# Head norms of the linear mixers and of gated linear attention: from 512 columns on 128 equal rows to 128 columns for four token blocks

**Profiler page.** How to read it: one execution, slowest core, us unless ns; L and a number is a source line. 1 busy time by engine, 2 the same in 40 slices (tenths; PEclk the granted TensorE clock), 3 DMA queues, 4 the chain that set the end, 5 groups by cost and what they waited for, 6 DMA issues and landing times. The chain is left out here.

```text
span 3136.6 us, 41494 instructions
## 1 busy us (share of the span) xinstructions
PE 2688.8 (86%) x14728; PEld 1976.9 (63%) x14728; DVE 1556.6 (50%) x2965; ACT 1020.9 (33%) x1613; POOL 795.0 (25%) x393
## 2 busy tenths in 40 slices
PE   3998779977898769958869889999997987789997
PEld 2776353335684533337766778878886865578886
DVE  6787652246776543356517654733638134441112
ACT  3646331117465231133127331112113332232222
POOL 0541031102440311102310222322323300334443
PEclk9999879988998879979989989999998988899999
DMA  7540048944620169734410112412423210122322
GB/s 250 217 144 30 14 166 340 351 140 144 226 82 9 41 271 355 256 122 154 161 74 1 41 73 82 154 68 74 161 76 119 94 64 1 64 84 93 107 84 77
DMA packets 99845, 397.25 MB, mean 127 GB/s; under 512 B 16968, under 2 KB 26600, under 8 KB 79344
## 3 DMA queue, kind: packets, MB, share of 16 engines
q1 hardware_dynamic: 70752, 302.49, 27.1%
q0 software_dynamic: 28800, 92.30, 7.8%
q10 hardware_dynamic: 144, 0.52, 0.0%
HBM read 489.11 MB, written 23.59 MB: 163 GB/s over the span
## 5 line engine op out<-in xcount | busy, mean ns | idle before, releaser
L399 POOL TENSOR_TENSOR 17_w_part<-weights_raw,17_w_part 128x2048 fp32r<-128x2048 f32 (+2 forms) x44 | 146.8, 3339 | 405.4 <-ACT 17_w_part L353 405.4
L2576 DVE TENSOR_TENSOR ffn_silu<-ffn_silu,PS 128x512 f32<-128x512 f32 x66 | 37.5, 596 | 414.0 <-ACT ffn_silu L2558 414.0
L2322 PE MATMUL PS<-one_weights_more,10_h_tokens 128*64 128x512 f32 (+1 forms) x1024 | 231.4, 604 | 2.6 <-DVE 10_h_tokens L2432 2.6
L239 PE MATMUL PS<-ffn_h_parts,17_w_part 128*128 128x512 f32 (+1 forms) x640 | 203.5, 338 | 8.6 <-DVE ffn_out_t L1826 7.8
L399 POOL TENSOR_TENSOR 31_w_part<-weights_raw,31_w_part 128x2048 fp32r<-128x2048 f32 (+2 forms) x36 | 149.8, 4162 | 212.8 <-ACT 31_w_part L353 212.8
L240 PE MATMUL PS<-ffn_h_parts,17_w_part 128*128 128x512 f32 (+1 forms) x640 | 202.4, 338 | 0.0
L399 POOL TENSOR_TENSOR 3_w_part<-weights_raw,3_w_part 128x1024 fp32r<-128x1024 f32 (+1 forms) x52 | 143.0, 2750 | 214.0 <-ACT 3_w_part L353 214.0
L2558 ACT ACTIVATE ffn_silu<-PS 128x512 f32<-128x512 f32 x66 | 32.4, 526 | 404.2 <-PE PS L244 378.4
L2322 PEld LDWEIGHTS PS<-one_weights_more,10_h_tokens 128*64 128x64 f32 x1024 | 78.2, 139 | 133.6 <-issue 129.8
L239 PE MATMUL PS<-one_mix_parts,3_w_part 128*128 128x512 f32 x352 | 142.5, 405 | 15.7 <-ACT 3_w_part L353 15.7
L240 PE MATMUL PS<-one_mix_parts,3_w_part 128*128 128x512 f32 x352 | 140.9, 400 | 0.0
(11 more groups left out here) (655 smaller groups left out, 6747.2 us busy)
## 6 DMA issues: line engine op xcount, KB each, us to landing
one_weights_more<-in_w_gu SPq DMA_DIRECT2D x128, 1024.0 KB
one_weights_more<-in_w_down SPq DMA_DIRECT2D x64, 1024.0 KB, 8.6
weights_raw<-in_f_gu SPq DMA_DIRECT2D x44, 1024.0 KB, 4.8
one_values<-in_w_ada POOLq DMA_DIRECT2D x32, 1024.0 KB
weights_raw<-in_w_proj SPq DMA_DIRECT2D x60, 512.0 KB, 3.4
ffn_shared<-in_w_ada POOLq DMA_DIRECT2D x24, 1024.0 KB, 6.9
weights_raw<-in_w_ada SPq DMA_DIRECT2D x32, 512.0 KB
two_ab_mod_w<-in_w_ada POOLq DMA_DIRECT2D x16, 1024.0 KB, 5.3
```

Source lines behind the costliest of these rows:

```text
L239: nc.tensor.matmul(out, w[0], x[1], start=(j == 0), stop=False)
L399: self.nc.gpsimd.tensor_tensor(self.part[:, u, 1], self.raw[:, u], self.part[:, u, 0].bitcast(F32), ALU.subtract).then_inc(self.count["spl ...
L2322: mm = nc.tensor.matmul(M.PS[rows(h), 2 + i % 2, :], h_[:, i % 2, k, rows(h)], weights(i, h, k * 2 * FE), start=(k == 0), stop=(k == KD - 1))
L2576: ins = nc.vector.tensor_tensor(sl[:, u, off:off + nt], sl[:, u, off:off + nt], M.PS[:, 4 * u + 2 + a, 0:nt], ALU.mult)
```

**Starting point.**

| | us |
|---|---|
| time, median of 3 runs | 3130.03 (3129.63 to 3134.49) |
| span of the profiled execution | 3136.6 |
| PE busy | 2688.8 (86%) |
| DVE busy | 1556.6 (50%) |
| ACT busy | 1020.9 (33%) |

**Reference program.**

```python
def head_norm(x):                     # per token and head of 64 features
    mu = jnp.mean(xf, axis=-1, keepdims=True)
    var = jnp.mean(jnp.square(xf - mu), axis=-1, keepdims=True)
    return ((xf - mu) * lax.rsqrt(var + LN_EPS)).astype(x.dtype)
...
    o_b = (head_norm(y_r).reshape(bsz, seq, MIX_RET) * jax.nn.silu(rg)).astype(h.dtype)
...
        h = num / jnp.maximum(jnp.abs(den), jnp.exp(-m_q))[..., None]
...
    h_t = jax.nn.sigmoid(heads(mo, N_HEADS_MLSTM).astype(jnp.float32)) * h_tilde
    o_c = head_norm(h_t).reshape(bsz, seq, MIX_MLSTM).astype(h.dtype)
```

```python
def gla_output(o, g, head_norm_w):
    o = rmsnorm(jnp.transpose(o, (0, 2, 1, 3)), head_norm_w)      # o * rsqrt(mean(o*o) + RMS_EPS) * w
    return (o * jax.nn.silu(g.reshape(B, T, H, dv).astype(jnp.float32))).reshape(B, T, H * dv)
```

**Patch.** Both norms take the sum of squares with a matmul that has 32 weight columns instead of 128, once for each block of 128 tokens, and put the four results on rows 32b to 32b+31 of 128 columns. Square root and reciprocal are taken of that tile, 128 x 128 for a chunk of the linear mixers (in each group of 32 rows, 16 belong to one head and 16 to the other) and 128 x 256 for two heads of GLA. A second set of four matmuls, with new constant matrices that pick row 32b (`L_ROW`, `J_ROW`, 512 columns more in each constant tensor), spreads the result to 128 rows x 512 columns in PSUM, where the product with the values reads it. In the linear mixers the floor of mLSTM is added by matmuls into the same sums instead of by DVE. In GLA the product with weight and gate is made ahead of the norm, and the norms of the first two heads move in between the later steps.

```diff
--- before.py
+++ after.py
@@ -83,14 +83,16 @@
 
 L_HEAD = NH_R * T
 L_UP = L_HEAD + P
-L_SELH = L_UP + P
+L_ROW = L_UP + P
+L_SELH = L_ROW + TT * P
 L_SELP = L_SELH + NH_M * P
 L_N = L_SELP + NH_M // 2 * P
 
 
 J_ROT, J_MASK, J_COS, J_SIN, J_RST = 0, P, 3 * P, 3 * P + T, 3 * P + 2 * T
 J_DFT = J_RST + TA
-J_N = J_DFT + 2 * P
+J_ROW = J_DFT + 2 * P
+J_N = J_ROW + TT * P
 FFN = 2816
 
 
@@ -1063,7 +1065,7 @@
 
 
 
-    s = take(M, "s_done p_done pv_done e_done z_done y_done mean cen sq var sd norm done step")
+    s = take(M, "s_done p_done pv_done e_done z_done y_done floor_sq mean cen sq var root inv spread done step")
     CHUNKS = (2, 3, 0, 1)
     PAIRS = len(CHUNKS) * TT
     half = PAIRS
@@ -1071,6 +1073,7 @@
         pb = ctx.enter_context(M.nc.sbuf_tensor(f"{M.blocks}_lin_p", [P, 4, T], F32))
         eb = ctx.enter_context(M.nc.sbuf_tensor(f"{M.blocks}_lin_e", [P, 4, T], F32))
         den = ctx.enter_context(M.nc.sbuf_tensor(f"{M.blocks}_lin_den", [P, 2, T], F32))
+        rn = ctx.enter_context(M.nc.sbuf_tensor(f"{M.blocks}_lin_root", [P, 4, P], F32))
         block = ctx.enter_context(nc.Block())
         heads = B.L[:, L_HEAD:L_HEAD + P]
 
@@ -1082,7 +1085,10 @@
             return n % 2 + 6 * (n // 2 % 2)
 
         def norm_bank(j):
-            return M.PS[:, 4 + j % 2, :]
+            return M.PS[:, (4, 5, 4, 0)[j], :]
+
+        def narrow(j):
+            return norm_bank(j)[:, 0:P]
 
         @block.tensor
         def _(pe):
@@ -1114,13 +1120,27 @@
 
             def mean(j):
                 pe.wait_ge(s["z_done"], j + 1)
-                if j >= 2:
-                    pe.wait_ge(s["sd"], j - 1)
+                if j == 2:
+                    pe.wait_ge(s["done"], 1)
                 nc.tensor.matmul(norm_bank(j), heads, B.Y[:, CHUNKS[j], :], start=True, stop=True).then_inc(s["mean"], 1)
 
             def var(j):
+                if j < 2:
+                    pe.wait_ge(s["floor_sq"], j + 1)
                 pe.wait_ge(s["sq"], j + 1)
-                nc.tensor.matmul(norm_bank(j), heads, eb[:, j, :], start=True, stop=True).then_inc(s["var"], 1)
+                terms = [eb[:, j, :], den[:, j, :]] if j < 2 else [eb[:, j, :]]
+                for n, x in enumerate(terms):
+                    for b in range(TT):
+                        mm = nc.tensor.matmul(narrow(j)[32 * b:32 * b + 32], heads[:, HD - 16:HD + 16],
+                                              x[:, b * P:(b + 1) * P], start=(n == 0), stop=(n == len(terms) - 1))
+                mm.then_inc(s["var"], 1)
+
+            def spread(j):
+                pe.wait_ge(s["inv"], j + 1)
+                for b in range(TT):
+                    mm = nc.tensor.matmul(norm_bank(j)[:, b * P:(b + 1) * P], B.L[:, L_ROW + b * P:L_ROW + (b + 1) * P],
+                                          rn[:, j, :], start=True, stop=True)
+                mm.then_inc(s["spread"], 1)
 
             scores(0)
             for p in range(PAIRS):
@@ -1131,8 +1151,12 @@
                     mean((5, 9, 12).index(p))
                 if p in (7, 11, 14):
                     var((7, 11, 14).index(p))
+                if p in (10, 14):
+                    spread((10, 14).index(p))
             mean(3)
+            spread(2)
             var(3)
+            spread(3)
 
         @block.vector
         def _(dve):
@@ -1169,15 +1193,14 @@
                 y = B.Y[:, CHUNKS[j], :]
                 nc.vector.tensor_tensor(y, y, norm_bank(j), ALU.subtract).then_inc(s["cen"], 1)
 
-            def add_floor(j):
-                dve.wait_ge(s["var"], j + 1)
-                nc.vector.tensor_tensor(den[:, j, :], norm_bank(j), den[:, j, :], ALU.add).then_inc(s["sd"], 1)
+            def inverse(j):
+                dve.wait_ge(s["root"], j + 1)
+                nc.vector.reciprocal(rn[:, j, :], rn[:, j, :]).then_inc(s["inv"], 1)
 
             def norm(j):
                 g = CHUNKS[j]
-                y, r = B.Y[:, g, :], den[:, j, :] if j < 2 else eb[:, j, :]
-                dve.wait_ge(s["norm"], j + 1)
-                step(nc.vector.reciprocal(r, r))
+                y, r = B.Y[:, g, :], norm_bank(j)
+                dve.wait_ge(s["spread"], j + 1)
                 if g >= 2:
                     nc.vector.tensor_tensor(B.mixT[:, 4 + g, :], y, r, ALU.mult).then_inc(s["done"], 1)
                 else:
@@ -1192,12 +1215,14 @@
                 if p in (7, 11, 14):
                     centre((7, 11, 14).index(p))
                 if p in (9, 13):
-                    add_floor((9, 13).index(p))
-                if p == 10:
+                    inverse((9, 13).index(p))
+                if p == 11:
                     norm(0)
             norm(1)
+            inverse(2)
             centre(3)
             norm(2)
+            inverse(3)
             norm(3)
 
         @block.scalar
@@ -1213,17 +1238,15 @@
 
                 if j < 2:
                     act.wait_ge(s["y_done"], j + 1)
-                    nc.scalar.activation(den[:, j, :], den[:, j, :], ACT.Square, scale=EPS ** 0.5)
+                    nc.scalar.activation(den[:, j, :], den[:, j, :], ACT.Square,
+                                         scale=EPS ** 0.5).then_inc(s["floor_sq"], 1)
                 act.wait_ge(s["cen"], j + 1)
                 nc.scalar.activation(eb[:, j, :], B.Y[:, CHUNKS[j], :], ACT.Square).then_inc(s["sq"], 1)
 
             def roots(j):
-                if j < 2:
-                    act.wait_ge(s["sd"], j + 1)
-                    nc.scalar.activation(den[:, j, :], den[:, j, :], ACT.Sqrt).then_inc(s["norm"], 1)
-                else:
-                    act.wait_ge(s["var"], j + 1)
-                    nc.scalar.activation(eb[:, j, :], norm_bank(j), ACT.Sqrt, bias=M.eps[:, 0:1]).then_inc(s["norm"], 1)
+                act.wait_ge(s["var"], j + 1)
+                nc.scalar.activation(rn[:, j, :], narrow(j), ACT.Sqrt,
+                                     bias=M.eps[:, 0:1] if j >= 2 else 0.0).then_inc(s["root"], 1)
 
             def copy(j):
                 act.wait_ge(s["pv_done"], TT * (j + 1))
@@ -3217,12 +3240,13 @@
 
 
 
-    s = take(M, "par att masked pv sq ssum sd rstd norm done")
+    s = take(M, "par att masked pv sq ssum sd rstd spread norm done")
     with ExitStack() as ctx:
         am = ctx.enter_context(M.nc.sbuf_tensor(f"{M.blocks}_gla_att", [P, 4, 2 * P], F32))
         hw = ctx.enter_context(M.nc.sbuf_tensor(f"{M.blocks}_gla_hw", [P, 2], F32))
         sq = ctx.enter_context(M.nc.sbuf_tensor(f"{M.blocks}_gla_sq", [P, 4, T], F32))
         nm = ctx.enter_context(M.nc.sbuf_tensor(f"{M.blocks}_gla_nm", [P, 4, T], F32))
+        rn = ctx.enter_context(M.nc.sbuf_tensor(f"{M.blocks}_gla_root", [P, 2, 2 * P], F32))
         block = ctx.enter_context(nc.Block())
         N = 2 * TT
 
@@ -3234,6 +3258,9 @@
 
         def rows(e):
             return slice(64 * e, 64 * e + 64)
+
+        def sums_bank(c):
+            return M.PS[:, 2 + 2 * c, 0:2 * P]
 
         @block.sync
         def _(sp):
@@ -3269,21 +3296,59 @@
                 mm.then_inc(s["pv"], 1)
 
             keep_clock(nc, M, M.PS[:, 7, 0:3 * P], 5)
+            def sums(c):
+                pe.wait_ge(s["norm"], 2 * c + 2)
+                pe.wait_ge(s["sq"], 2 * c + 2)
+                for e in range(2):
+                    for b in range(TT):
+                        mm = nc.tensor.matmul(sums_bank(c)[32 * b:32 * b + 32, e * P:(e + 1) * P],
+                                              M.K[:, K_ONE:K_ONE + 32],
+                                              sq[:, 2 * c + e, b * P:(b + 1) * P], start=True, stop=True)
+                mm.then_inc(s["ssum"], 1)
+
+            def spread(c):
+                pe.wait_ge(s["rstd"], c + 1)
+                for e in range(2):
+                    for b in range(TT):
+                        mm = nc.tensor.matmul(M.PS[:, 2 + 2 * c + e, b * P:(b + 1) * P],
+                                              B.K2[:, J_ROW + b * P:J_ROW + (b + 1) * P], rn[:, c, e * P:(e + 1) * P],
+                                              start=True, stop=True)
+                    mm.then_inc(s["spread"], 1)
+
             for p in range(N + 1):
                 if p < N:
                     scores(p)
                 if p >= 1:
                     values(p - 1)
-            pe.wait_ge(s["masked"], 2 * N)
-            for h in range(4):
-                pe.wait_ge(s["sq"], h + 1)
-                if h >= 2:
-                    pe.wait_ge(s["sd"], h - 1)
-                nc.tensor.matmul(M.PS[:, 6 + h % 2, :], M.K[:, K_ONE:K_ONE + P], sq[:, h, :], start=True,
-                                 stop=True).then_inc(s["ssum"], 1)
+                if p == TT + 1:
+                    sums(0)
+                if p == TT + 2:
+                    spread(0)
+            sums(1)
+            spread(1)
 
         @block.vector
         def _(dve):
+            def inverse(c):
+                dve.wait_ge(s["sd"], c + 1)
```

(53 more changed lines are left out.)

**Effect.** The kernel now needs 0.82% less time.

| | us |
|---|---|
| time before, median of 4 runs | 3131.77 (3129.63 to 3134.49) |
| time after, median of 4 runs | 3107.67 (3103.38 to 3113.93) |
| ratio after to before | 0.9918, 95% interval 0.9902 to 0.9934 |
| span of the profiled execution after | 3105.6 |

A forecast was written before the change was run, and what follows sets the result against it. The prediction took DVE's reciprocal to bound the kernel where the change acts. GLA was to gain about 8 us and the two linear-mixer layers about 7, so 3130 - 8 - 7 = 3115 us, range 3107 to 3124.

The forecast's parts named there:

- A reciprocal scales with its columns, 0.85 us for 128 and 1.7 for 256: DVE, both norms: a 128 x 512 reciprocal takes 3.35 us, one of 128 columns about 0.85, of 256 about 1.7.
- GLA's end falls from 22.4 to about 10 us: GLA, last values to last product: 22.4 us becomes about 10, with sums 2.3, reciprocal 1.7, spread and products 3.1.
- GLA's steps get 4.6 us longer by sums and spread: GLA's steps, paced by PE: the first pair's sums and spread add 4.6 us, leaving GLA about 8 us net gain.
- Behind the pairs of the linear mixers the chain of the last chunk sets the end, 8.8 us instead of 12.2: Linear mixers, behind the last values, each layer: last chunk's chain of about 8.8 us replaces 12.2, gaining 3.4 us.
- Within the pairs the removed stall of 2.6 us and PE's new work cancel: Linear mixers' pairs: PE's 2.58 us stall goes, some 4.6 us of sums and spread come, partly in idle time; taken as even.
- The lower clock doubles every set of small matmuls: GLA and mixers, strongest way to the other side: twelve more sets on the path use up the 15 us, giving 3131 us.
- The gain passes the barriers: Whole kernel: each stage ends in a barrier, so the gain reaches the end, 3130 - 8 - 7 = 3115 us.

**Why the prediction had the direction and the places right, and the size too small.**

The main cause of the gain is the shorter reciprocal on DVE. In the two norms twelve reciprocals of full 128 x 512 tiles stood, 3.35 us each; now eight of 128 columns (0.94) and two of 256 (1.75) do, 11.1 us instead of 40.2. With three further reciprocals put ahead of each of the new ones, and everything else as changed, the kernel took 1.0017 of the time before (1.0005 to 1.0028): the gain of 0.82% was gone. It could be this large since the matmuls that the short tile needs cost little: a set of sums 0.42 us and a set that spreads the result 1.16, a set being four matmuls, one for each token block. The Trainium skill, "VectorE: DVE Perf Modes", section "First, the fixed hardware budget", says that the reciprocal is made of iterative-divide operations with a repeat count of 8. This trace shows what it takes, 3.35 us for a tile whose product takes 0.69.

The prediction said 15 us faster, from 3130 to 3115 us, with 3107 to 3124 as the range. The medians give 24 us (ratio 0.9918, 0.9902 to 0.9934; on 3130 us that is 3104), and the stretches that the change touches 27.2 us in the traces. In the linear mixers "the pairs" are here the stretch from the first norm's mean to the last matmul with the values. Point by point:

- *A reciprocal scales with its columns, 0.85 us for 128 and 1.7 for 256.* Right, a little low: 0.94 and 1.75.
- *GLA's end falls from 22.4 to about 10 us.* The sum is right, 9.77, but partly by luck, as two errors met in it: the sums took 0.64 us, not 2.3, and the last spread with its products took 4.5 us, not 3.1, since its matmuls ran at half the full clock (granted 0.50) behind two idle stretches of PE.
- *GLA's steps get 4.6 us longer by sums and spread.* Too much: 2.85, as 0.65 us of sums stood where 2.3 were put. GLA gained 9.8 us instead of 8.
- *Behind the pairs of the linear mixers the chain of the last chunk sets the end, 8.8 us instead of 12.2.* Right in kind: 7.8 us in the first layer and 8.4 in the second, where the last spread took 1.82 us instead of 1.16, at a granted clock of 0.61 in its window.
- *Within the pairs the removed stall of 2.6 us and PE's new work cancel.* This is the step that failed: it put the net at nothing. The pairs gained 4.6 us in each layer, 9.2 in all, of the 12 that the forecast lacks. Both sides of it were mis-sized:
  - PE's new work, put at 4.6 us a layer. A set of sums was priced like four matmuls with 128 weight columns, 1.16 us. It takes 0.42. With 128 weight columns, so at the forecast price, the three stretches gained 15.3 us instead of 27.2 and the kernel was at 0.9965 of the time before instead of 0.9918. The price of the sums is thus 12 us of the result. That 15.3 is so near the forecast 15 is luck in part: GLA then gained 6.3 us where 8 were forecast, and the pairs 1.3 in each layer where nothing was.
  - The removed reciprocal. It cost the pairs 5.1 us, not its stall of 2.6: with that one reciprocal and its product moved behind the pairs in the kernel before, the pairs were 5.1 us shorter. Behind the stall PE waited another 0.81 us for the second chunk's squares, which came late, and its granted clock fell to 0.51 for 3.4 us, which made matmuls that otherwise take 1.08 us take 1.94. With the stall gone the granted clock was 1.00 through the same stretch. By these numbers, as an estimate, PE's new work cost the pairs 0.5 us (5.1 less the 4.6 gained), and 3.8 at the forecast price of the sums (5.1 less 1.3).
- *The lower clock doubles every set of small matmuls.* That happened to the last spread in GLA (3.79 us instead of 2.05) and in part to the last one of the second layer's mixers (1.82 instead of 1.16), both behind idle stretches of PE, and cost 2.4 us. The sets in the pairs and in GLA's steps ran at a granted clock of 1.00, between other matmuls. The forecast's sum for this case is also off: twelve sets at a further 1.16 us are 13.9, which gives 3129 us and not 3131.
- *The gain passes the barriers.* Right as far as the intervals tell: the linear mixers alone gained 16.6 us (11 to 23) of time for 18.1 in their stretches.

Why the sums are cheap was measured by itself: eight sums of 32 weight columns take 0.65 us if consecutive ones go to different groups of 32 rows, 1.91 us if all go to the same group, and eight of 128 weight columns 2.05. The Trainium skill, "TensorEngine Tiling (Array Packing)", section "Tiling Modes", lists four tiles of 128 x 32 and says that different tiles can load weights and multiply in parallel. The runs agree: 2.05 to 0.65 is a factor of 3.2.

What stays open: the profiled executions differ by 31.0 us, 3.8 more than the three stretches, and 1.2 of that is there at 76 us, ahead of all that the change touches. The medians differ by less than the profiled executions, and no run was made on the rest. In the profiled executions of four variants of the two kernels the parts outside the three stretches were between 9.2 us shorter and 3.6 us longer than in the kernel before, so 3.8 there need not come from the change.

**What to carry to other kernels.**

Before a root or reciprocal is taken of a tile with equal rows, count the different values in it: here 512 columns with one or two values each became 128 for every tile, and the two sets of small matmuls around it cost less than one long reciprocal. Put narrow matmuls that follow one another on different groups of 32 rows, and price them from such a set and not from one with 128 weight columns. When an instruction stalls PE inside a dense stretch, price the stall with the low clock behind it: here a stall of 2.6 us came to 5.1 with a late operand and the low clock behind it.

**What the runs showed of the hardware that was not expected.**

- Sums of 32 weight columns on the four groups of rows in turn: 0.65 us for eight, against 1.91 on one group. A set on one group saves next to nothing against 128 columns (2.05).
- Two values matmuls, four instructions of 512 columns, took 1.94 us at a granted clock of 0.51 and 1.08 at 1.00. The clock fell at 352.1, some 2 us after PE had gone on working at 349.9; the stretch with the stall, in which PE had worked 2.02 of 4.60 us, was still at 1.00.
